# Gathered V rows combined on TensorE: float32 products with a diagonal of the weights

## The chip, the cores and the metric

The kernel runs on one core of one Trainium2 chip. The metric is the device time of one execution in microseconds, as the median of several executions. Activations, weights and results are float32.

## What is computed

One decoder layer: two kinds of self-attention, a cross attention, and then PEER, a layer of product-key experts in which each expert is a single neuron. The change lies in the last part:

```
def peer(xn, w_pq, sub_keys1, sub_keys2, expert_u, expert_v):
    ...
    def one(args):
        x_c, e_c, g_c = args
        u = expert_u[e_c]
        a = jnp.einsum('td,thkd->thk', x_c, u).astype(jnp.float32)
        w = (g_c * jax.nn.gelu(a, approximate=False)).astype(x_c.dtype)
        return jnp.einsum('thk,thkd->td', w, expert_v[e_c])
    ...
h = h + peer(...)
return rms_norm(h, g_final)
```

There are 256 tokens, 8 heads, 16 experts for each token and head, and rows of 2048 float32 numbers. Every token has its own experts. The rows of U are dotted with the token, the dots pass through gelu and the gate, and with these weights the rows of V are summed into the residual `h`.

## The kernel before

Up to about 884 us of the span the kernel works on projections, attention and the product that gives the queries; there TensorE, with splits of float32 numbers into two parts, is the busiest engine. Nothing of that is touched by the change.

The rest of the span is the expert stage. The tokens lie in two tiles of 128 (`t` is 0 or 1), one token to a partition. For every tile there are 8 heads, so the stage makes 16 rounds, counted 0 to 15 ("head" in the code). In a round, for each k of 16:

- GpSimd (line 501) gathers one row of U for each of the 128 tokens into slot k of `expert_rows`: 128 rows of 8 KB, 1 MB in one indirect DMA. Later in the round it gathers the rows of V into the same slot.
- VectorE multiplies the slot with the tokens in `mt_rows` and sums along the row (line 1207, `dots`): one column of `act_in`.
- ScalarE takes gelu of the 16 columns (line 807) and VectorE makes `weight` of them (lines 1215 and 1217).
- VectorE multiplies the V rows in slot k by the weight of their token and adds them to `h` (line 1222, `combine`), over all 2048 columns.

Between `dots` and `combine` of a round VectorE picks the experts of the next round (`route`, lines 1124 to 1177). There are 16 slots. Every use of a slot, by line 1207 or line 1222, counts up `rows_used`, and GpSimd waits for that count before it gathers into the slot again. Its queue is strictly in the order U0 to U15, V0 to V15 of a round, then U0 to U15 of the next. So the V gather of slot k waits for the dot of slot k, and the U gather of the next round waits for the combine of slot k in this one. The first gathers of round 0 wait instead for TensorE and VectorE to be done with the memory under their slots.

At the end of each tile comes the last RMS norm (`norm_of`, lines 1245 to 1256) and two writes of 512 KB to the output for each tile. TensorE has no instruction in the expert stage.

Of the kernel before, what the change touches and what calls it, by code (L numbers as in the profile page):

```python
# [124 lines left out]
def decoder_layer(nc, x, mem, positions, freqs, g_attn, w_in, g_q_a, w_uq, g_kv_a, w_ukv, g_mla_o,  # L125
# [3 lines left out]
    with ctx:  # L129
# [78 lines left out]
        mean = sb("mean", [P, N_COLS])  # L208
        root = sb("root", [P, N_COLS])
        rstd = sb("rstd", [P, N_COLS])  # L210
        mx = sb("mx", [P, 8])
        nmx = sb("nmx", [P, 8])
        den = sb("den", [P, 8])
# [30 lines left out]
        gate_sum = [sb(f"gate_sum{n}", [P, 1]) for n in range(2)]  # L244
        gate_inv = [sb(f"gate_inv{n}", [P, 1]) for n in range(2)]
        counts = sb("counts", [P, TOPK])

        bank = [ctx.enter_context(nc.psum_tensor(f"bank{n}", [P, NCH], F32)) for n in range(8)]

# [30 lines left out]
        rows_used = sem("rows_used")  # L280


        L_in = Linear(w_in, 0, 0)
# [150 lines left out]
        def _(pool):  # L434
# [79 lines left out]
        def _(act):  # L514
# [288 lines left out]
                               accum_out=gate_sum[parity][:, 0:1]).then_inc(gates_ready, 1)  # L803

            def gelu(head):
                act.wait_ge(rows_used, head * 2 * TOPK + TOPK)
# [6 lines left out]
            def head_pairs(a, b):  # L813
                with act.Fori(a, b) as i:
                    for parity in range(2):
                        head_no = 2 * i + parity
                        gelu(head_no)
                        gates(head_no + 1, 1 - parity)
                        stage(head_no + 2)

            head_pairs(0, heads // 4)

            act.wait_ge(residual, 3)
            squares_of(N_OUT, [(h[:, 0, :], scr[:, 0, :])])
            head_pairs(heads // 4, heads // 2 - 1)
            gelu(heads - 2)
            gates(heads - 1, 1)
            gelu(heads - 1)

            act.activation(root[:, N_OUT:N_OUT + 1], mean[:, N_OUT:N_OUT + 1], ACT.Sqrt)  # L830
            act.wait_ge(residual, 4)
            squares_of(N_OUT + 1, [(h[:, 1, 0:D // 2], scr[:, 1, 0:D // 2])])


        @block.vector
        def _(dve):
# [323 lines left out]
            def route_ids(head, parity):  # L1160

                for s in range(2):
                    r.mark(dve.tensor_tensor(hot[s], spot_f[:, s, :].unsqueeze(2).to_broadcast((P, TOPK, TOPK)),
                                             counts[:, :].unsqueeze(1).to_broadcast((P, TOPK, TOPK)), ALU.is_equal))
                r.wait()
                for s in range(2):
                    r.mark(dve.tensor_tensor(hot[s], hot[s],  # L1167
                                             top_f[:, s, :].unsqueeze(1).to_broadcast((P, TOPK, TOPK)), ALU.mult))
                r.wait()
                for s in range(2):  # L1170
                    r.mark(dve.tensor_reduce(chosen[:, s, :], hot[s], AX, ALU.add))
                r.wait()

                if not isinstance(head, int) or head >= 2:
                    dve.wait_ge(rows_used, (head - 1) * 2 * TOPK)
# [5 lines left out]
            def route(head, parity):  # L1181
                route_half(head, 0)
# [20 lines left out]
            def dots(head, t):  # L1203

                for k in range(TOPK):
                    dve.wait_ge(rows_landed[k], 32 * head + 16)
                    dve.tensor_tensor_reduce(expert_rows[:, SLOTS[k], :], expert_rows[:, SLOTS[k], :], mt_rows[:, t, :], 1.0, 0.0,  # L1207
                                             ALU.mult, ALU.add, act_in[:, k:k + 1]).then_inc(rows_used, 1)

            def combine(head, t, parity):  # L1210

                dve.sem_clear(vec_route)
                r = Own(dve, vec_route)
                dve.wait_ge(gates_ready, head + 1)
                r.link(dve.reciprocal(gate_inv[parity][:, :], gate_sum[parity][:, :]))
                dve.wait_ge(activated, head + 1)
                r.link(dve.scalar_tensor_tensor(out=weight, in0=act_out, scalar=gate_inv[parity][:, 0:1],  # L1217
                                                in1=gate[parity][:, :], op0=ALU.mult, op1=ALU.mult))
# [6 lines left out]
            for t in range(T):  # L1225
                first = ROUTER_HEADS * t
                stop = ROUTER_HEADS // 2 - (t == T - 1)

                def pair(i, last=False):
                    for parity in range(2):  # L1230
                        head_no = first + 2 * i + parity
                        dots(head_no, t)
                        if not (last and parity):
                            route(head_no + 1, 1 - parity)
                        combine(head_no, t, parity)

                if t == 0:
                    pair(0)
                with dve.Fori(1 if t == 0 else 0, stop) as i:
                    pair(i)  # L1240
                if t == T - 1:
                    pair(stop, True)

                dve.wait_ge(rows_used, heads // T * (t + 1) * 2 * TOPK)
                dve.sem_inc(residual, 1)
                if t == T - 1:

                    own.link(dve.tensor_tensor_reduce(scr[:, 1, D // 2:D], h[:, t, D // 2:D], h[:, t, D // 2:D], 1.0, 0.0,
                                                      ALU.mult, ALU.add, ssq[:, N_COLS - 1:N_COLS]))
                    dve.wait_ge(squares, NORMS.index(N_OUT + t) + 1)  # L1250
                    own.link(dve.tensor_tensor(ssq[:, N_OUT + t:N_OUT + t + 1], ssq[:, N_OUT + t:N_OUT + t + 1],
                                               ssq[:, N_COLS - 1:N_COLS], ALU.add))
                norm_of(N_OUT + t, [(1, D)])
                dve.wait_ge(gain_landed, 32)
                for a in range(0, D, D // 2):
                    dve.scalar_tensor_tensor(out=mt_rows[:, t, a:a + D // 2], in0=h[:, t, a:a + D // 2],
                                             scalar=rstd[:, N_OUT + t:N_OUT + t + 1], in1=final_gain[:, a:a + D // 2],
                                             op0=ALU.mult, op1=ALU.mult).then_inc(normed, 1)

        @block.tensor  # L1260
        def _(pe):
# [241 lines left out]
                step(kind, j)  # L1503


# [1 line left out]
_NAMES = ['x', 'mem', 'positions', 'freqs', 'g_attn', 'w_in', 'g_q_a', 'w_uq', 'g_kv_a', 'w_ukv', 'g_mla_o',  # L1507
          'g_moba_o', 'w_out', 'g_cross', 'g_mem', 'w_cq', 'w_ck', 'w_cv', 'w_co', 'g_ffn', 'w_pq', 'sub_keys1',
# [26 lines left out]
```

## Time and profile before

| | |
|---|---|
| median of 3 executions | 2240.05 us (2239.01 to 2241.0) |
| span of the profiled execution | 2238.0 us |
| first dot of round 0 | 883.2 us |
| last combine of round 15 ends | about 2230.1 us |
| VectorE busy | 1809.4 us (81%) |
| TensorE busy | 852.8 us (38%), all before 884 us |
| GpSimd busy | 1058.3 us (47%) |
| gathers | 512 of 1 MB, 536.9 MB in all |

In the profile, a row of the timeline gives the start, the duration, the engine, the line, the operation, its tiles, and how many like it follow each other. "idle before" is the time for which the engine stood still ahead of it, with what ended that. A row of windows gives, for a stretch, the busy time of each engine, the granted clock of TensorE (1.00 is full speed), the busy share of the 16 DMA engines, and what they moved. A row of a source line gives minimum, median and maximum of its instructions.

### The profile page before, as it was taken

The numbers are of one execution on the slowest core, as the hardware profiler recorded it, in microseconds if no ns is written. First come the engines' busy times: TensorE is split into PE (matmuls) and PEld (weight loads), VectorE is DVE, ScalarE is ACT, GpSimd is POOL, SyncE is SP. The second block draws the span as 40 slices with busy tenths as digits, with TensorE's granted clock in tenths as the row PEclk, the third lists the DMA queues.
The fourth block names the chain that finished last, engine by engine and source line by source line (L and its number), as shares of the span: only waits on it lengthen the run. The fifth ranks groups of instructions, "written<-read, shape, count | busy, mean of one in ns | idle before, by whom it ended". The sixth has DMA issues, their size and how long they took to land.

```text
span 2238.0 us, 14707 instructions
## 1 busy us (share of the span) xinstructions
PE 852.8 (38%) x3994; PEld 697.2 (31%) x3994; DVE 1809.4 (81%) x2013; ACT 472.7 (21%) x700; POOL 1058.3 (47%) x569
## 2 busy tenths in 40 slices
PE   8999999899999997000000000000000000000000
PEld 6887888678877886000000000000000000000000
DVE  5547545666545565999999999999999999999999
ACT  6435344564533452000000000001000000000000
POOL 2006000200000004787687686685687686686682
PEclk9999999999999999555555555555555555555555
DMA  8664655125543558999999999999999999999994
GB/s 266 191 180 149 212 186 175 56 85 183 176 168 122 185 176 355 422 422 387 386 421 388 392 416 388 389 418 388 363 415 388 393 413 388 394 416 387 394 413 181
DMA packets 148967, 684.11 MB, mean 306 GB/s; under 512 B 12888, under 2 KB 15280, under 8 KB 82864
## 3 DMA queue, kind: packets, MB, share of 16 engines
q0 software_dynamic: 73728, 536.90, 58.6%
q1 hardware_dynamic: 74400, 144.22, 20.2%
q10 hardware_dynamic: 784, 2.30, 0.3%
q8 instruction: 29, 0.48, 0.1%
q14 instruction: 26, 0.21, 0.0%
HBM read 681.28 MB, written 2.10 MB: 305 GB/s over the span
## 4 chain that ended last, share of the span: by engine, by line
DVE 56%; PE 17%; issue 4%; DMA 1%; ACT 0%; DVEq 0%; ACTq 0%; SPq 0%
DVE h L1222 26%; DVE arena L1207 24%; PE bank L1295 5%; PE bank L1293 5%; PE bank L1294 5%; DVE arena L1129 1%; DVE arena L1125 1%; PE bank L1346 1%; DVE arena L1128 1%; DVE arena L1126 1%; DVE arena L1124 1%; PE bank L1353 1%; PE bank L1364 1%; DMA arena<-in_w_pq_dram 1%; DVE arena L1167 1%
## 5 line engine op out<-in xcount | busy, mean ns | idle before, releaser
L501 POOL DMA_INDIRECT arena<-in_expert_u_dram,expert_id x256 | 522.3, 2040 | 701.3 <-PE bank L1295 444.3
L1222 DVE SCALAR_TENSOR_TENSOR h<-arena,h 128x2048 f32<-128x2048 f32 x256 | 602.1, 2352 | 15.3 <-DVE arena L1217 2.5
L887 DVE TENSOR_TENSOR w_lo<-arena,w_hi 128x1024 fp32r<-128x1024 f32 (+1 forms) x266 | 341.5, 1287 | 309.4 <-ACT w_hi L567 308.2
L1207 DVE CUSTOM_DVE_ANT_0 arena<-arena,mt 128x2048 f32<-128x2048 f32 x256 | 567.6, 2285 | 0.0
L501 POOL DMA_INDIRECT arena<-in_expert_v_dram,expert_id x256 | 470.8, 1839 | 95.5 <-issue 76.2
L567 ACT CAST w_hi<-arena 128x1024 fp32r<-128x1024 f32 (+1 forms) x266 | 276.3, 1040 | 347.8 <-PE bank L1295 312.1
L1293 PE MATMUL bank<-w_hi,xt_a_hi 128*128 128x512 f32 (+1 forms) x808 | 315.9, 391 | 4.4 <-DVE w_lo L887 3.4
L1295 PE MATMUL bank<-w_hi,xt_a_lo 128*128 128x512 f32 (+1 forms) x808 | 313.0, 387 | 0.0
L1294 PE MATMUL bank<-w_lo,xt_a_hi 128*128 128x512 f32 (+1 forms) x808 | 312.8, 387 | 0.0
L807 ACT ACTIVATE arena<-arena 128x16 f32<-128x16 f32 x16 | 3.5, 216 | 1084.1 <-DVE arena L1207 1084.1
L1293 PEld LDWEIGHTS bank<-w_hi,xt_a_hi 128*128 128x128 f32 x808 | 152.4, 189 | 37.7 <-issue 6.2
L1295 PEld LDWEIGHTS bank<-w_hi,xt_a_lo 128*128 128x128 f32 x808 | 152.1, 188 | 30.8
L1294 PEld LDWEIGHTS bank<-w_lo,xt_a_hi 128*128 128x128 f32 x808 | 152.3, 188 | 29.6
L1293 PE MATMUL bank<-w_hi,xt_b_hi 128*128 128x512 f32 x256 | 103.1, 403 | 0.0
L1295 PE MATMUL bank<-w_hi,xt_b_lo 128*128 128x512 f32 x256 | 99.9, 390 | 0.0
L1294 PE MATMUL bank<-w_lo,xt_b_hi 128*128 128x512 f32 x256 | 99.7, 389 | 0.0
L360 POOL TENSOR_TENSOR arena<-scr,cos 128x64 f32<-128x64 f32 (+1 forms) x2 | 1.5, 734 | 169.9 <-ACT scr L577 169.3
L360 POOL TENSOR_TENSOR mt<-arena,cos 128x1024 f32<-128x1024 f32 (+1 forms) x3 | 5.9, 1954 | 138.0 <-DVE arena L893 137.6
L1294 PEld LDWEIGHTS bank<-w_lo,xt_b_hi 128*128 128x128 f32 x256 | 48.1, 188 | 10.5 <-issue 1.0
L1293 PEld LDWEIGHTS bank<-w_hi,xt_b_hi 128*128 128x128 f32 x256 | 48.1, 188 | 10.3 <-issue 1.0
L1295 PEld LDWEIGHTS bank<-w_hi,xt_b_lo 128*128 128x128 f32 x256 | 48.1, 188 | 10.3
L872 DVE SCALAR_TENSOR_TENSOR xt_a_lo<-bank,gains,xt_a_hi 128x256 fp32r<-128x256 f32 x70 | 28.6, 476 | 6.6 <-ACT xt_a_hi L552 6.6
(169 smaller groups left out, 853.0 us busy)
## 6 DMA issues: line engine op xcount, KB each, us to landing
arena<-in_w_in_dram SPq DMA_DIRECT2D x56, 512.0 KB, 4.4
arena<-in_w_ck_dram SPq DMA_DIRECT2D x32, 512.0 KB, 4.0
arena<-in_w_cv_dram SPq DMA_DIRECT2D x32, 512.0 KB, 3.6
arena<-in_w_out_dram SPq DMA_DIRECT2D x32, 512.0 KB, 3.6
arena<-in_w_cq_dram SPq DMA_DIRECT2D x32, 512.0 KB, 3.7
arena<-in_w_co_dram SPq DMA_DIRECT2D x32, 512.0 KB, 3.6
arena<-in_w_pq_dram SPq DMA_DIRECT2D x32, 512.0 KB, 3.6
arena<-in_expert_u_dram,expert_id POOLq DMA_INDIRECT x256, 9.2
```

Source lines behind the costliest of these rows:

```text
L501: pool.indirect_dma_start(out=expert_rows[:, SLOTS[k], :], out_offset=None, in_=table[:, :], in_offset=bass.IndirectOffsetOnAxis(ap=expert ...
L567: act.copy(w_parts[0][:, b, :, 0:n], raw[:, b, :, 0:n]).then_inc(split_hi, 1)
L872: ins = dve.scalar_tensor_tensor(out=lo[:, 2 * j + k, :], in0=src[:, k * SEQ:(k + 1) * SEQ], scalar=gains[:, gain + 2 * j + k:gain + 2 * j ...
L887: dve.tensor_tensor(w_parts[1][:, b, :, 0:n], raw[:, b, :, 0:n], w_parts[0][:, b, :, 0:n].bitcast(F32), ALU.subtract).then_inc(split_lo, 1)
L1124: r.link(dve.max(tops[:, 0:8], values))
L1125: r.mark(dve.match_replace(left, tops[:, 0:8], values, LEAST))
L1126: r.mark(dve.max_index(places[:, 0:8], tops[:, 0:8], values))
L1207: dve.tensor_tensor_reduce(expert_rows[:, SLOTS[k], :], expert_rows[:, SLOTS[k], :], mt_rows[:, t, :], 1.0, 0.0, ALU.mult, ALU.add, act_in ...
L1222: dve.scalar_tensor_tensor(out=h[:, t, :], in0=expert_rows[:, SLOTS[k], :], scalar=weight[:, k:k + 1], in1=h[:, t, :], op0=ALU.mult, op1=A ...
L1293: pe.matmul(to, x_hi, w[0][:, k, :], start=(at + k == 0), stop=False)
L1294: pe.matmul(to, x_hi, w[1][:, k, :], start=False, stop=False)
L1295: ins = pe.matmul(to, x_lo, w[0][:, k, :], start=False, stop=(at == len(units) - 1 and k == UB - 1))
```

## The change

`combine` leaves VectorE. The weights of a round are no longer applied to the rows directly: for each k ScalarE makes a 128x128 matrix `diag[:, k, :]` that holds the 128 weights on its diagonal (the identity, each row scaled by its token's weight). TensorE multiplies it with the gathered rows, in four float32 products of 512 columns, and adds the result up in four PSUM banks over all 8 rounds of a tile: banks 0 to 3 for the first tile, 4 to 7 for the second. At the end of a tile VectorE adds the four banks to `h` (`finish`), ScalarE squares each piece, and the norm follows as before. The count `rows_used` is split: `dotted` lets the V gathers go, `combined`, counted by TensorE, lets the U gathers of the next round go. `weights` is now made between the two halves of the routing step.

```
-            def combine(head, t, parity):
-                ...
-                for k in range(TOPK):
-                    dve.wait_ge(rows_landed[k], 32 * head + 32)
-                    dve.wait_ge(rows_used, head * 2 * TOPK + TOPK + k)
-                    dve.scalar_tensor_tensor(out=h[:, t, :], in0=expert_rows[:, SLOTS[k], :], scalar=weight[:, k:k + 1],
-                                             in1=h[:, t, :], op0=ALU.mult, op1=ALU.add).then_inc(rows_used, 1)
+            def combine(head, t, first=False, last=False):
+
+                for k in range(TOPK):
+                    pe.wait_ge(rows_landed[k], 32 * head + 32)
+                    pe.wait_ge(diagonal, head * TOPK + k + 1)
+                    for c in range(CHUNKS):
+                        ins = pe.matmul(bank[CHUNKS * t + c][:, :], diag[:, k, :],
+                                        expert_rows[:, SLOTS[k], c * NCH:(c + 1) * NCH],
+                                        start=(first and k == 0), stop=(last and k == TOPK - 1))
+                        if last and k == TOPK - 1 and c < CHUNKS - 1:
+                            ins.then_inc(summed, 1)
+                    ins.then_inc(combined, 1)
+            def diagonals(head):
+
+                act.wait_ge(weighted, head + 1)
+                if not isinstance(head, int) or head:
+                    act.wait_ge(combined, head * TOPK)
+                for k in range(TOPK):
+                    act.activation(diag[:, k, :], ident[:, :], ACT.Copy,
+                                   scale=weight[:, k:k + 1]).then_inc(diagonal, 1)
-                        if v or not isinstance(head, int) or head:
-
-                            hold(pool, rows_used, head * 2 * TOPK + v * TOPK + k - ROWS + 1, passed)
+                        if v:
+                            hold(pool, dotted, head * TOPK + k + 1, passed)
+                        elif not isinstance(head, int) or head:
+                            hold(pool, combined, (head - 1) * TOPK + k + 1, passed)
+                    else:
+                        route_half(head_no + 1, 0)
+                        weights(head_no, parity)
+                        route_rest(head_no + 1, 1 - parity)
+            def finish(t):
+
+                for c in range(CHUNKS):
+                    if c == CHUNKS - 1:
+                        dve.wait_ge(combined, heads // T * (t + 1) * TOPK)
+                    else:
+                        dve.wait_ge(summed, (CHUNKS - 1) * t + c + 1)
+                    at = slice(c * NCH, (c + 1) * NCH)
+                    dve.tensor_tensor(h[:, t, at], h[:, t, at], bank[CHUNKS * t + c][:, :], ALU.add).then_inc(residual, 1)
```

On VectorE, around the end of a round in the program before, `weight` (line 1217) comes behind the whole routing step, and the combines behind it:

```order
L1171 TENSOR_REDUCE arena<-arena 128x16
L1176 TENSOR_SCALAR neg_best1<-arena 128x1 [waits vec_route]
L1177 SCALAR_TENSOR_TENSOR expert_id1<-arena 128x16
L1212 ISA [waits vec_route]
L1215 RECIPROCAL gate_inv0<-gate_sum0 128x1 [waits gates_ready]
L1217 SCALAR_TENSOR_TENSOR arena<-arena,gate_inv0,gate0 128x16 [waits activated,vec_route]
L1222 SCALAR_TENSOR_TENSOR h<-arena,h 128x2048 [waits rows_used,rows_landed0,vec_route]
L1222 SCALAR_TENSOR_TENSOR h<-arena,h 128x2048 [waits rows_used,rows_landed1]
```

At the same place in the changed program, `weight` (line 1241) stands behind the first half of the routing step only:

```order
L1231 ISA arena 128x1
L1160 ISA
L1149 MAX arena<-arena 128x8 [waits half_staged]
L1150 MATCH_REPLACE arena<-arena 128x128 [waits vec_route]
L1151 MAX_INDEX arena<-arena 128x8
L1153 MAX arena<-arena 128x8 [waits vec_route]
L1154 MAX_INDEX arena<-arena 128x8 [waits vec_route]
L1237 RECIPROCAL gate_inv0<-gate_sum0 128x1 [waits gates_ready,vec_route]
L1241 SCALAR_TENSOR_TENSOR arena<-arena,gate_inv0,gate0 128x16 [waits activated,vec_route]
```

No instruction of 2048 columns follows the weight any more; the next such one on VectorE is the first dot of the next round.

On ScalarE, in the changed program, the sixteen diagonals stand between the gelu of a round (line 811) and the gate of the next (line 806):

```order
L811 ACT_TABLE_LOAD
L811 ACTIVATE arena<-arena 128x16 [waits dotted]
L819 ACTIVATE diag<-ident,arena 128x128 [waits combined,weighted]
L819 ACTIVATE diag<-ident,arena 128x128 x15
L806 ACT_TABLE_LOAD
```

The rows of line 819 are new; before, the gelu (line 807) and the gate (line 802) followed each other directly.

## Rows read from the trace of the kernel before

**Rows 1.** The page: busy time of the engines; DMA share in 40 slices.

```profile
PE 852.8 (38%) x3994; PEld 697.2 (31%) x3994; DVE 1809.4 (81%) x2013; ACT 472.7 (21%) x700; POOL 1058.3 (47%) x569
...
DMA  8664655125543558999999999999999999999994
```

**Rows 2.** The timeline of VectorE, one round from its first dot on.

```profile
1305.73 2.29 DVE L1207 CUSTOM_DVE_ANT_0 arena<-arena,mt 128x2048 f32<-128x2048 f32 x1
...
1341.13 0.29 DVE L1124 MAX8 arena<-arena 128x8 f32<-128x128 f32 x1
...
1342.84 0.30 DVE L1124 MAX8 arena<-arena 128x8 f32<-128x128 f32 x1
...
1351.83 38.16 DVE L1222 SCALAR_TENSOR_TENSOR h<-arena,h 128x2048 f32<-128x2048 f32 x16 [0.21 <-DVE arena L1217]
1389.91 2.28 DVE L1207 CUSTOM_DVE_ANT_0 arena<-arena,mt 128x2048 f32<-128x2048 f32 x1
```

**Rows 3.** The timeline of GpSimd in the same round, at its end.

```profile
1340.11 1.91 POOL L501 DMA_INDIRECT arena<-in_expert_v_dram,expert_id  x1 [0.30 <-issue]
1342.32 0.93 POOL L501 DMA_INDIRECT arena<-in_expert_v_dram,expert_id  x1 [0.30 <-issue]
1355.00 2.38 POOL L501 DMA_INDIRECT arena<-in_expert_u_dram,expert_id  x1 [11.74 <-DVE h L1222]
```

**Rows 4.** Windows in that round: PE busy, clock, DMA share, GB/s.

```profile
1346.00:1352.00 6.00, 0.00 (x0) 0.50 1.02 425
1352.00:1358.00 6.00, 0.00 (x0) 0.50 0.51 213
```

**Rows 5.** Windows: PE, PEld, DVE, ACT, POOL busy, clock, DMA share, GB/s.

```profile
875.00:880.00 5.00, 4.05 (x21) 3.11 (x20) 0.75 (x1) 0.69 (x1) 1.47 (x2) 1.00 1.00 418
...
890.00:900.00 10.00, 0.00 (x0) 0.00 (x0) 10.00 (x9) 0.00 (x0) 8.48 (x6) 0.50 1.01 422
```

**Rows 6.** Source line 501, the gathers: from issue to landing.

```profile
DMA to landing us min/median/max: 6.5/10.2/19.4
```

**Rows 7.** The timeline of VectorE in round 0: first dot, and what follows the last.

```profile
883.22 2.30 DVE L1207 CUSTOM_DVE_ANT_0 arena<-arena,mt 128x2048 f32<-128x2048 f32 x1
...
918.63 0.29 DVE L1124 MAX8 arena<-arena 128x8 f32<-128x128 f32 x1
```

**Rows 8.** The timeline of TensorE: two float32 products of 512 columns.

```profile
628.82 1.88 PE L1364 MATMUL bank<-arena 128*128 128x512 f32 x4
630.14 0.79 PE L1293 MATMUL bank<-w_hi,xt_b_hi 128*128 128x512 f32 x1
```

**Rows 9.** Source line 1364, the same products: durations in ns.

```profile
L1364 PEld LDWEIGHTS bank<-arena x32: 187/189/192, 628.6 to 696.6; 128*128 128x128 f32 x32
L1364 PE MATMUL bank<-arena x32: 590/592/595, 628.8 to 697.0; 128*128 128x512 f32 x32
```

**Rows 10.** Windows of TensorE in attention: busy, granted clock, DMA share, GB/s.

```profile
412.00:414.00 2.00, 2.00 (x6) 0.50 0.00 0
...
416.00:418.00 2.00, 2.00 (x11) 0.50 0.00 0
418.00:420.00 2.00, 2.00 (x10) 1.00 0.00 0
```

**Rows 11.** Windows in attention: PE, PEld, DVE, ACT, POOL busy, clock, DMA.

```profile
430.00:440.00 10.00, 8.81 (x55) 6.34 (x53) 7.39 (x25) 7.09 (x26) 0.00 (x0) 1.00 0.00 0
```

**Rows 12.** The timeline of TensorE at half clock: products of split parts.

```profile
405.44 0.63 PE L1294 MATMUL bank<-w_lo,xt_a_hi 128*128 128x512 f32 x1
405.87 0.63 PE L1295 MATMUL bank<-w_hi,xt_a_lo 128*128 128x512 f32 x1
```

**Rows 13.** Groups of ScalarE and VectorE by line and form: busy us, mean ns.

```profile
L739 ACT ACTIVATE arena<-bank,rden 128x128 f32<-128x128 f32 x6 | 1.9, 363 | 7.5 <-issue 7.5
...
L902 DVE TENSOR_TENSOR h<-h,bank 128x512 f32<-128x512 f32 x8 | 5.1, 684 | 1.4 <-PE bank L1295 1.4
```

**Rows 14.** The timeline of the tail: last dot, last combines, mean.

```profile
2187.98 2.29 DVE L1207 CUSTOM_DVE_ANT_0 arena<-arena,mt 128x2048 f32<-128x2048 f32 x1
...
2190.90 39.18 DVE L1222 SCALAR_TENSOR_TENSOR h<-arena,h 128x2048 f32<-128x2048 f32 x16
...
2231.74 0.15 DVE L844 TENSOR_SCALAR mean<-ssq 128x1 f32<-128x1 f32 x1
```

**Rows 15.** The page, DMA issues: the writes of the output.

```profile
out_dram<-mt SPq DMA_DIRECT2D x4, 512.0 KB, 4.7
```

More of the change, by code:

```diff
@@ L210, in decoder_layer @@
         rstd = sb("rstd", [P, N_COLS])
+        out_ssq = sb("out_ssq", [P, T * CHUNKS])
         mx = sb("mx", [P, 8])
@@ L246, in decoder_layer @@
         counts = sb("counts", [P, TOPK])
+        diag = sb("diag", [P, TOPK, P])
         bank = [ctx.enter_context(nc.psum_tensor(f"bank{n}", [P, NCH], F32)) for n in range(8)]
@@ L279, in decoder_layer @@
         rows_landed = [sem(f"rows_landed{n}") for n in range(ROWS)]
-        rows_used = sem("rows_used")
+        dotted, weighted, diagonal = sem("dotted"), sem("weighted"), sem("diagonal")
+        combined, summed = sem("combined"), sem("summed")
         L_in = Linear(w_in, 0, 0)
@@ L811, in _, with head_pair, out_squares @@
             stage(1)
[L813 to L825, printed above, removed]
+            def head_pair(i):
+                for parity in range(2):
+                    head_no = 2 * i + parity
+                    gelu(head_no)
+                    diagonals(head_no)
+                    gates(head_no + 1, 1 - parity)
+                    stage(head_no + 2)
+            head_pair(0)
+            with act.Fori(1, heads // 4 + 1) as i:
+                head_pair(i)
+            def out_squares(t):
+                for c in range(CHUNKS):
+                    act.wait_ge(residual, 3 + CHUNKS * t + c)
+                    ins = act.activation(scr[:, t, c * NCH:(c + 1) * NCH], h[:, t, c * NCH:(c + 1) * NCH], ACT.Square,
+                                         accum_out=out_ssq[:, CHUNKS * t + c:CHUNKS * t + c + 1])
+                ins.then_inc(squares, 1)
+                root_of(N_OUT + t, 1)
+            out_squares(0)
+            with act.Fori(heads // 4 + 1, heads // 2 - 1) as i:
+                head_pair(i)
             gelu(heads - 2)
+            diagonals(heads - 2)
             gates(heads - 1, 1)
             gelu(heads - 1)
+            diagonals(heads - 1)
             act.activation(root[:, N_OUT:N_OUT + 1], mean[:, N_OUT:N_OUT + 1], ACT.Sqrt)
-            act.wait_ge(residual, 4)
-            squares_of(N_OUT + 1, [(h[:, 1, 0:D // 2], scr[:, 1, 0:D // 2])])
+            out_squares(1)
         @block.vector
@@ L1174, in route_ids @@
                 if not isinstance(head, int) or head >= 2:
-                    dve.wait_ge(rows_used, (head - 1) * 2 * TOPK)
+                    dve.wait_ge(combined, (head - 1) * TOPK)
                 r.mark(dve.tensor_scalar(neg_best[parity][:, :], best[:, 0:1], -1.0, None, ALU.mult))
@@ L1179, in route_ids, with route_rest @@
                 dve.sem_inc(routed, 1)
-            def route(head, parity):
-                route_half(head, 0)
+            def route_rest(head, parity):
                 route_half(head, 1)
@@ L1207, in dots, with weights @@
                     dve.tensor_tensor_reduce(expert_rows[:, SLOTS[k], :], expert_rows[:, SLOTS[k], :], mt_rows[:, t, :], 1.0, 0.0,
-                                             ALU.mult, ALU.add, act_in[:, k:k + 1]).then_inc(rows_used, 1)
-            def combine(head, t, parity):
-                dve.sem_clear(vec_route)
-                r = Own(dve, vec_route)
+                                             ALU.mult, ALU.add, act_in[:, k:k + 1]).then_inc(dotted, 1)
+            def weights(head, parity):
@@ L1214, in combine @@
                 dve.wait_ge(gates_ready, head + 1)
                 r.link(dve.reciprocal(gate_inv[parity][:, :], gate_sum[parity][:, :]))
+                if not isinstance(head, int) or head:
+                    dve.wait_ge(diagonal, head * TOPK)
                 dve.wait_ge(activated, head + 1)
-                r.link(dve.scalar_tensor_tensor(out=weight, in0=act_out, scalar=gate_inv[parity][:, 0:1],
-                                                in1=gate[parity][:, :], op0=ALU.mult, op1=ALU.mult))
@@ L1219, in combine @@
-                for k in range(TOPK):
-                    dve.wait_ge(rows_landed[k], 32 * head + 32)
-                    dve.wait_ge(rows_used, head * 2 * TOPK + TOPK + k)
-                    dve.scalar_tensor_tensor(out=h[:, t, :], in0=expert_rows[:, SLOTS[k], :], scalar=weight[:, k:k + 1],
-                                             in1=h[:, t, :], op0=ALU.mult, op1=ALU.add).then_inc(rows_used, 1)
[L1225 to L1252, printed above, removed]
@@ new lines, in weights, with pair @@
+                dve.scalar_tensor_tensor(out=weight, in0=act_out, scalar=gate_inv[parity][:, 0:1],
+                                         in1=gate[parity][:, :], op0=ALU.mult, op1=ALU.mult).then_inc(weighted, 1)
+            def pair(i, t, last=False):
+                for parity in range(2):
+                    head_no = 2 * i + parity
+                    dots(head_no, t)
+                    if last and parity:
+                        dve.sem_clear(vec_route)
+                        r.n = 0
+                        weights(head_no, parity)
+                    else:
+                        route_half(head_no + 1, 0)
+                        weights(head_no, parity)
+                        route_rest(head_no + 1, 1 - parity)
@@ new lines, in finish @@
+            def finish(t):
[6 more added lines that the diff above has]
+                    dve.tensor_tensor(h[:, t, at], h[:, t, at], bank[CHUNKS * t + c][:, :], ALU.add).then_inc(residual, 1)
+                dve.wait_ge(squares, NORMS.index(N_OUT + t) + 1)
+                own.link(dve.tensor_reduce(ssq[:, N_OUT + t:N_OUT + t + 1], out_ssq[:, CHUNKS * t:CHUNKS * (t + 1)], AX,
+                                           ALU.add))
@@ L1258, in _ @@
                                              op0=ALU.mult, op1=ALU.mult).then_inc(normed, 1)
+            pair(0, 0)
+            with dve.Fori(1, heads // 4) as i:
+                pair(i, 0)
+            pair(heads // 4, 1)
+            finish(0)
+            with dve.Fori(heads // 4 + 1, heads // 2 - 1) as i:
+                pair(i, 1)
+            pair(heads // 2 - 1, 1, True)
+            finish(1)
         @block.tensor
@@ L1503, in _ @@
                 step(kind, j)
+            def combine(head, t, first=False, last=False):
+                for k in range(TOPK):
+                    pe.wait_ge(rows_landed[k], 32 * head + 32)
+                    pe.wait_ge(diagonal, head * TOPK + k + 1)
+                    for c in range(CHUNKS):
+                        ins = pe.matmul(bank[CHUNKS * t + c][:, :], diag[:, k, :],
[4 more added lines that the diff above has]
+                    ins.then_inc(combined, 1)
+            chunks_out(pe, L_pq.c0 + CHUNKS)
+            groups_out(pe, n_groups)
+            for t in range(T):
+                head0 = ROUTER_HEADS * t
+                combine(head0, t, first=True)
+                with pe.Fori(head0 + 1, head0 + ROUTER_HEADS - 1) as i:
+                    combine(i, t)
+                combine(head0 + ROUTER_HEADS - 1, t, last=True)
 _NAMES = ['x', 'mem', 'positions', 'freqs', 'g_attn', 'w_in', 'g_q_a', 'w_uq', 'g_kv_a', 'w_ukv', 'g_mla_o',
```

2 lines of the change are left out of this document (1 added, 1 removed).

## The prediction

> **What bounds the kernel now.** I read the page first. VectorE is busy for 1809 of 2238 us, and the DMA share stands at 9 tenths or more through the whole expert stage, so two resources are nearly full there [rows 1]. Which of them sets the pace shows in the timeline of one round. VectorE runs without a gap: 16 dots from 1305.7 to 1341.1, that is 2.21 us each; routing to 1351.8; 16 combines in 38.2 us, 2.39 us each; the next round's first dot starts at 1389.9 [rows 2]. Round time: 1389.9 - 1305.7 = **84.2 us**, all of it VectorE work. VectorE sets the end now.
>
> The DMA engines are right behind. A round gathers 32 MB-sized pieces, 32 x 1.0486 MB = 33.6 MB. While they are fed they move 421 to 425 GB/s; once in the round the rate falls to half for a window of 6 us [rows 4, 5]. That is where GpSimd waited 11.7 us for the first combine before it could issue the next U gather [rows 3]. At 421 GB/s a gather takes 2.49 us and a round 33.6 / 0.421 = **79.7 us**. So however much is taken from VectorE, the round can fall by no more than about 4.5 us unless the DMA itself gets faster.
>
> **The change part by part.** I write E for the moment at which the last dot of a round ends.
>
> *VectorE* loses 38.2 us per round. What stays is 16 x 2.21 = 35.4 us of dots and some 10.7 us of routing, 46 us of 79.7: it no longer bounds, and dots wait for U rows. The end of a tile, with its added four banks at 0.68 us each [rows 13], fits in this idle time for the first tile.
>
> *ScalarE* gains 16 diagonals of 128x128. The nearest row is a scaled activation of that size, 0.36 us [rows 13]: 5.8 us per round, and TensorE needs only the first of them to start. The rest hide under TensorE.
>
> *TensorE* gets 4 float32 products of 512 columns for each k. Such a product is two records in the trace. Four records (two products) last 1.88 us with the last lasting 0.592, so they start (1.88 - 0.59) / 3 = 0.43 us apart [rows 8, 9]; their weight loads of 0.19 us lie under them. One k costs 8 x 0.43 = **3.43 us**, a round 54.9 us at full clock. That is more than one gather (2.49 us), so once started TensorE is always behind the landings of V and has no gap inside a round. Between two rounds it is idle for some 20 us. The trace shows what follows an idle stretch: the granted clock stands at 0.50, busy, in three windows from 412 to 418 us, and at 1.00 from 418 on [rows 10]. I charge each round with 6 us at half clock, so **3 us** extra; from below this is 0.
>
> The Trainium skill, TensorE: Matmul & The Clock Gate, section "HAM oscillation", says that bursts of products separated by DMA waits each start at the low clock. The rows just named agree with that, and by the page alone the same charge would be due in every round.
>
> *When TensorE starts.* After E come the first routing half, 1.7 us [rows 2], `weight`, about 0.5, a diagonal, 0.4, and the handing over and a weight load, 0.4: E + 3.0. Last product of the round: E + 3.0 + 3 + 54.9 + 0.2 = E + 61.1.
>
> *Who waits for that.* GpSimd's U gathers of the next round, slot by slot. Slot 15 is let go at E + 61.1, issued 0.3 later, and lands at the earliest 6.5 us after its issue [rows 6]: E + 67.9. The DMA cannot deliver it sooner than a full round after its predecessor, which landed at E - 2.3: E + 77.4. So in steady state TensorE's chain is **9.5 us early** and the DMA sets the pace. The V gathers behind them in GpSimd's strict queue have their dots done by then. GpSimd itself needs 1.24 us for a gather when VectorE is quiet and one VectorE instruction's time (2.2 us) when it is not [rows 3]; both are under 2.49.
>
> *Round 0 is different*, since its first gathers were issued early and the DMA is ahead. Dots of round 0 run 883.2 to 918.7 [rows 7], unchanged, so E0 = 918.7. TensorE's chain gives the last U row of round 1 at 918.7 + 67.9 = 986.6, and E1 = 986.6 + 2.3 = **988.9**. Fourteen rounds at 79.7 follow, and the first tile's output, 2 x 512 KB, is 2.5 us more for a DMA that is now the bound [rows 15]: E15 = 988.9 + 1115.8 + 2.5 = **2107.2**. Before, it was 2190.3 [rows 14]: 83 us earlier.
>
> *The tail gives some of it back.* The last combines ended 2230.1 before, 39.8 after E15. Now no routing stands ahead, so TensorE starts at E15 + 1.3 and ends 3 + 54.9 + 0.2 later: E15 + 59.4 = 2166.6. From there to the end it was 7.9 us; now the last bank's addition (0.68) and a square of 512 columns stand in place of a half-row square, which I put at 0.3 more: 8.2. Span: 2166.6 + 8.2 = **2174.8**. The median of the runs lies 2 us above the profiled span, so **2177 us**: a gain of 83.1 less 19.9 us.
>
> The bounds: the DMA rate, 418 to 425 GB/s when fed [rows 4, 5], moves 14 rounds by +8 to -11 us. Without the clock's cost the two exposed bursts give 6 us less.
>
> **The rivals.**
>
> *A. TensorE stays at half clock* (slower side). For it: its clock has stood at 0.50 for the whole expert stage, it comes to each round from idleness, and most entries of its stationary matrix are zero. At 0.50 instead of 1.00 I take twice the time, 0.86 us for a float32 record: the split parts, one pass of 512 columns, start 0.43 us apart at that clock [rows 12], which is what the slower float32 record needs at full clock. A k then costs 6.86 us and a round 109.8. Then each round is 3.0 + 109.8 + 0.3 + 6.5 + 2.3 = 121.9 us, E15 = 918.7 + 15 x 121.9 = 2747, and the span 2747 + 1.3 + 109.8 + 8.2 = 2866. Against it: in attention, where its work is float32 products and transposes and it is busy 88% of the time, the clock stays at 1.00 [rows 11], and it rose there while such work ran.
>
> *B. A k costs more than the pass says* (slower side). TensorE must wait for two counts for each k, and every product loads its weights anew. The point of decision: above 4.0 us per k TensorE's chain, 15.3 + 16x us, becomes the round, and E15 = 918.7 + 15 x (15.3 + 16x); the span passes 2238 at x = 4.2 us. If the weight loads (8 x 0.19 us) were not hidden, x = 4.95 and the span is 1160.9 + 256 x 4.95 = 2428. Against it: the four records in [rows 8] have four different loads and still start 0.43 apart.
>
> *C. The DMA still runs dry once a round.* Before, half of 6 us was lost [rows 4]. If a gap of 3 us stays, since GpSimd's first U gather still waits for the first k of the combine, 14 rounds lose 42: 2219. Against it: that first k is now done about E + 10 (it was E + 13), and the V gathers then in the queue keep the DMA busy to E + 37.
>
> *D. The DMA gets faster* when VectorE leaves it alone. Each per cent of rate is 0.8 us per round and 11 us in all; three per cent above the fed windows gives 2177 - 34 = 2143. Nothing in the rows goes above 425 GB/s, with VectorE busy or with TensorE [rows 4, 5]. The Trainium skill, DMA: Bandwidth & Descriptors, section "Anatomy of one DMA", gives bytes / 436e9 for the moving part; by that figure alone the span would shrink by another 36 us or so, and the trace shows 3% less than it.
>
> *E. The change frees nothing* because something that I don't see keeps the 84.2 us: 2240 + 20 for the tail, so about 2260.
>
> **How the numbers follow.** The DMA-bound forecast gets 0.70; A 0.06, B 0.07, C 0.09, D 0.05, E 0.03. The likeliest is 2177, its own range 2160 to 2195. To hold 8 in 10 the range reaches over C and to the lower bound of the rate: 2150 to 2222. About 0.2% (4.5 us) is what a measurement of this kernel can tell from no change. Faster by more: forecast, C, D and a few cases at the edge of B, 0.84; within: 0.03; slower: A, E and most of B, 0.13.
>
> **What would show it.** In the profile of the changed kernel: the DMA share at 1.0 with 420 GB/s or so through the stage, with no window at half; VectorE waiting for gathers ahead of its dots, with dots 2.49 us apart; TensorE's products 0.43 us apart and its granted clock at 0.50 at the start of each burst and 1.00 for the rest; rounds of 79.7 us from the second on, and the first near 70; GpSimd's U gathers released by TensorE every 3.4 us; last product some 60 us after the last dot. Wrong would be: products 0.86 us apart (A), or rounds longer than 80 us with GpSimd waiting for TensorE while the DMA share dips (B, C).

## The result and the profile after

| | before | changed |
|---|---|---|
| median | 2240.2 us (2239.01 to 2241.0) | 2177.45 us (2173.47 to 2180.9) |
| ratio to before | | 0.9719, interval 0.9705 to 0.9733 |
| span of the profiled execution | 2238.0 us | 2176.8 us |

The gain is 2.8%. The page of the changed kernel, to be read against [rows 1]:

```profile
PE 1771.2 (81%) x6042; PEld 1099.2 (50%) x6042; DVE 1232.3 (57%) x1764; ACT 551.5 (25%) x968; POOL 791.5 (36%) x569
...
DMA  8664655215543556999999999999999999999994
GB/s 267 192 187 151 205 189 176 87 39 186 188 156 119 184 183 241 422 380 401 422 421 421 422 423 422 422 422 422 422 422 422 422 422 422 422 422 422 422 422 183
...
L1538 PE MATMUL bank<-arena,diag 128*128 128x512 f32 x2048 | 916.8, 611 | 367.8 <-ACT diag L819 367.8
L1231 DVE CUSTOM_DVE_ANT_0 arena<-arena,mt 128x2048 f32<-128x2048 f32 x256 | 585.8, 2292 | 479.2 <-DMA arena<-in_expert_u_dram,expert_id 478.3
```

VectorE fell from 1809 to 1232 us of work, TensorE gained 917. The two are now the wrong engines to look at: the row that matters is GB/s. From the fourth slice of the expert stage on it reads 421 to 423 with no dip, up to the last slice (183), which holds the tail; the two low slices, 380 and 401, are round 1 and the start of round 2. VectorE, which works without a gap in [rows 2], stands idle for 478 us ahead of its dots, and the profile names the U gathers as what ended it.

Round by round, the gelu on ScalarE starts 0.1 us after the last dot, so its starts mark the rounds (the timeline of ScalarE; in square brackets the idle time before):

```profile
919.46 0.22 ACT L811 ACTIVATE arena<-arena 128x16 f32<-128x16 f32 x1 [31.35 <-DVE arena L1231]
989.59 0.22 ACT L811 ACTIVATE arena<-arena 128x16 f32<-128x16 f32 x1 [58.12 <-DVE arena L1231]
1071.15 0.21 ACT L811 ACTIVATE arena<-arena 128x16 f32<-128x16 f32 x1 [69.54 <-DVE arena L1231]
1150.66 0.22 ACT L811 ACTIVATE arena<-arena 128x16 f32<-128x16 f32 x1 [67.22 <-DVE arena L1231]
...
1628.10 0.22 ACT L811 ACTIVATE arena<-arena 128x16 f32<-128x16 f32 x1 [67.48 <-DVE arena L1231]
1710.96 0.22 ACT L811 ACTIVATE arena<-arena 128x16 f32<-128x16 f32 x1 [66.23 <-DVE arena L1231]
1791.46 0.22 ACT L811 ACTIVATE arena<-arena 128x16 f32<-128x16 f32 x1 [68.21 <-DVE arena L1231]
...
2110.55 0.22 ACT L811 ACTIVATE arena<-arena 128x16 f32<-128x16 f32 x1 [68.69 <-DVE arena L1231]
```

The first round takes 70.1 us, the second 81.6, an ordinary one 79.5, where [rows 2] show 84.2. The round from 1628.1 takes 82.9: the first tile's output is written there, issued at 1644.6 and landed within 10.3 us. The one after it takes 80.5, with no such write in it.

The bursts of TensorE (its timeline; 128 records are the 64 products of a round):

```profile
922.06 57.97 PE L1538 MATMUL bank<-arena,diag 128*128 128x512 f32 x128 [37.88 <-ACT diag L819]
992.10 57.11 PE L1538 MATMUL bank<-arena,diag 128*128 128x512 f32 x128 [12.07 <-ACT diag L819]
1073.93 57.15 PE L1538 MATMUL bank<-arena,diag 128*128 128x512 f32 x128 [24.72 <-ACT diag L819]
...
2111.73 57.06 PE L1538 MATMUL bank<-arena,diag 128*128 128x512 f32 x128 [21.75 <-ACT diag L819]
```

Windows at the start of the first burst (PE busy, granted clock, DMA share, GB/s):

```profile
922.00:924.00 2.00, 1.94 (x3) 0.50 1.00 418
924.00:926.00 2.00, 2.00 (x4) 0.50 1.03 430
926.00:928.00 2.00, 2.00 (x4) 0.57 0.99 414
928.00:930.00 2.00, 2.00 (x6) 1.00 1.03 422
```

The engine comes from 38 us of idleness, works at half clock for about 6 us, and then stays at 1.00.

And the windows of one round in the middle (PE, PEld, DVE, ACT, POOL busy, clock, DMA share, GB/s), which answer to [rows 4]:

```profile
1312.00:1318.00 6.00, 5.24 (x8) 2.37 (x9) 5.33 (x24) 5.68 (x17) 4.47 (x6) 0.60 1.00 418
1318.00:1324.00 6.00, 6.00 (x16) 2.65 (x15) 2.10 (x8) 2.37 (x5) 4.48 (x6) 1.00 1.01 419
1324.00:1330.00 6.00, 6.00 (x16) 2.65 (x15) 0.00 (x0) 0.00 (x0) 1.95 (x3) 1.00 1.03 429
...
1372.00:1378.00 6.00, 0.00 (x0) 0.00 (x0) 5.45 (x7) 0.00 (x0) 5.32 (x3) 0.74 1.00 418
```

The window at half rate is gone. Nothing has taken its place: of the fifteen windows from 1300 to 1390 us none is below 418 GB/s.

The chain of waits needs care here. For the stretch of that round it goes through TensorE's burst and one gather:

```profile
1312.76 57.22 PE bank L1538 x128
...
1370.77 16.45 DMA arena<-in_expert_u_dram,expert_id
```

So the chain puts most of the round on TensorE. But the gather that TensorE released last took 16.45 us to land, and the quickest gather before the change landed 6.5 us after its issue [rows 6]. I take the ten microseconds between the two as time spent in line behind other gathers, which the run with fewer bytes below bears out. That is slack of TensorE, which a chain of last releases cannot show.

### The profile page after: what moved, and what is told of

It reads as the page before. It is cut to its first block, busy times and chain, and to the rows that moved or that the text cites. A ratio compares the mean times of both kernels' runs of the same rounds, so it can differ in the third digit from the quotient of the medians.

```text
span 2176.8 us, 18762 instructions
## 1 busy us (share of the span) xinstructions
PE 1771.2 (81%) x6042; PEld 1099.2 (50%) x6042; DVE 1232.3 (57%) x1764; ACT 551.5 (25%) x968; POOL 791.5 (36%) x569
## 3 DMA queue, kind: packets, MB, share of 16 engines
q0 software_dynamic: 73728, 536.90, 59.4%
## 4 chain that ended last, share of the span: by engine, by line
PE 58%; DMA 13%; DVE 4%; issue 2%; ACT 1%; POOL 0%; DVEq 0%; POOLq 0%; ACTq 0%; SPq 0%
PE bank L1538 41%; DMA arena<-in_expert_u_dram,expert_id 12%; PE bank L1321 5%; PE bank L1319 5%; PE bank L1320 5%; DVE arena L1231 2%; PE bank L1372 1%; PE bank L1379 1%; PE bank L1390 1%; DMA arena<-in_w_pq_dram 1%; PE bank L1398 0%; ACT diag L819 0%; POOL arena L505 0%; DVE arena L1150 0%; DVE arena L1154 0%
## 5 line engine op out<-in xcount | busy, mean ns | idle before, releaser
L1538 PE MATMUL bank<-arena,diag 128*128 128x512 f32 x2048 | 916.8, 611 | 367.8 <-ACT diag L819 367.8
L1231 DVE CUSTOM_DVE_ANT_0 arena<-arena,mt 128x2048 f32<-128x2048 f32 x256 | 585.8, 2292 | 479.2 <-DMA arena<-in_expert_u_dram,expert_id 478.3
L1538 PEld LDWEIGHTS bank<-arena,diag 128*128 128x128 f32 x2048 | 401.0, 197 | 883.0 <-issue 608.5
L505 POOL DMA_INDIRECT arena<-in_expert_u_dram,expert_id x256 | 341.0, 1332 | 911.7 <-PE bank L1321 446.0
L505 POOL DMA_INDIRECT arena<-in_expert_v_dram,expert_id x256 | 385.3, 1505 | 78.0 <-issue 78.0
L819 ACT ACTIVATE diag<-ident,arena 128x128 f32<-128x128 f32 x256 | 76.5, 387 | 30.3 <-DVE arena L1241 30.3
L1319 PEld LDWEIGHTS bank<-w_hi,xt_b_hi 128*128 128x128 f32 x256 | 48.1, 188 | 10.3 <-issue 1.0
```

The source lines that it names most:

```text
L505: pool.indirect_dma_start(out=expert_rows[:, SLOTS[k], :], out_offset=None, in_=table[:, :], in_offset=bass.IndirectOffsetOnAxis(ap=expert ...
L819: act.activation(diag[:, k, :], ident[:, :], ACT.Copy, scale=weight[:, k:k + 1]).then_inc(diagonal, 1)
L1319: pe.matmul(to, x_hi, w[0][:, k, :], start=(at + k == 0), stop=False)
L1538: ins = pe.matmul(bank[CHUNKS * t + c][:, :], diag[:, k, :], expert_rows[:, SLOTS[k], c * NCH:(c + 1) * NCH], start=(first and k == 0), st ...
```

## The experiments

**One product more for each k.** Two sizes, 256 and 512 columns, to measure that slack from TensorE's side.

```
                     for c in range(CHUNKS):
+                        if c == 1 and not (last and k == TOPK - 1):
+                            pe.matmul(bank[CHUNKS * t][:, 0:256], diag[:, k, :],
+                                      expert_rows[:, SLOTS[k], 0:256], start=False, stop=False)
```

> The changed kernel with one more float32 product of 256 columns for each k, a repeat of part of the first one (so those 256 columns of V are added twice). TensorE's time per k goes from 3.43 to 3.86 us, 6.8 us more per round. My theory (the DMA sets the rounds from the second on, and TensorE's chain has 9.5 us to spare in each): only the first round and the tail pay, 2 x 6.8 = 13.7 us, so about 2191 us; the DMA share stays at 1.0 in the middle rounds. Rival (TensorE is the bound of the rounds, or its slack is under 6.8 us): up to 16 x 6.8 = 109 us more, 2286 us.

Measured: 2191.92 us (2186.48 to 2193.32), ratio to before 0.9775 (0.9759 to 0.9792). 14.5 us more where 13.7 were expected, not 109. The windows of 900 us in the middle, the changed kernel and this one (PE, PEld, DVE, ACT, POOL busy, clock, DMA share, GB/s):

```profile
1100.00:2000.00 900.00, 650.21 (x1456) 284.54 (x1455) 519.31 (x797) 94.88 (x252) 508.06 (x358) 0.86 1.01 422
```

```profile
1100.00:2000.00 900.00, 726.91 (x1809) 353.75 (x1808) 511.93 (x791) 94.87 (x252) 477.41 (x357) 0.90 1.01 420
```

77 us more work of TensorE in 900, at the same DMA rate within half a per cent. The fourteen rounds after the first take 80.1 us in the mean in both kernels; the first is 7.1 us longer and the tail 7.2.

> As the one before, with a repeated product of all 512 columns: 4.29 us per k, 13.7 us more per round. My theory: this is beyond the point at 4.0 us per k where TensorE's chain becomes the round. A round is then 15.3 + 16 x 4.29 = 83.9 us instead of 79.8, and the time 2177 + 13.7 (first round) + 14 x 4.1 + 13.7 (tail) = 2262 us, slower than before the change. If the slack were much larger than 9.5 us (the V landings or the GpSimd queue set the round in another way), only 27 us more: 2205 us.

Measured: 2247.7 us (2247.57 to 2249.15), ratio to before 1.0037 (1.0023 to 1.0051): 70 us more than the changed kernel, and a loss against the kernel before. Two marks of this run and windows between two bursts (PE busy, clock, DMA share, GB/s):

```profile
1332.49 0.22 ACT L811 ACTIVATE arena<-arena 128x16 f32<-128x16 f32 x1 [72.00 <-DVE arena L1231]
1415.94 0.22 ACT L811 ACTIVATE arena<-arena 128x16 f32<-128x16 f32 x1 [71.23 <-DVE arena L1231]
```

```profile
1318.00:1324.00 6.00, 4.64 (x11) 1.00 0.90 332
1324.00:1330.00 6.00, 0.00 (x0) 0.57 0.70 233
```

The round is 83.4 us (the mean of fifteen as well: 916.11 to 2167.12), and now the DMA runs short between bursts. Rival B's point of decision lies between 3.86 and 4.29 us per k, as worked out (4.0). The 14 us that the expectation was too high are 0.5 us per round in the chain's constant, some 7 us, an expert stage that began 3.3 us earlier in this run (its first mark is at 916.11), and a tail 1.3 us shorter than added up. The rest is that the 2177 us, to which the expectation added, hold some 4 us of rounds longer than 79.8 (80.1 in the mean), which do not come on top where TensorE sets the round.

**The weights made late.** One line moved, which undoes the placement of `weights`:

```
                         route_half(head_no + 1, 0)
-                        weights(head_no, parity)
                         route_rest(head_no + 1, 1 - parity)
+                        weights(head_no, parity)
```

> The changed kernel with the weights of a round made behind the whole routing step, as before the change, instead of between its halves. TensorE starts each burst but the last some 9 us later. My theory: the slack of 9.5 us per round just swallows it in the middle rounds; the first round pays 9 us, the last has no routing and pays nothing: 2186 us. Rival (the start of TensorE is on the path in every round, so placing the weights early is what makes the gain): 15 x 9 = 135 us more, 2312 us.

Measured: 2188.62 us (2187.88 to 2189.53), ratio to before 0.9769 (0.9753 to 0.9786), 11 us more than the changed kernel. Its bursts (timeline of TensorE):

```profile
927.04 57.42 PE L1538 MATMUL bank<-arena,diag 128*128 128x512 f32 x128 [46.03 <-ACT diag L819]
1005.58 57.42 PE L1538 MATMUL bank<-arena,diag 128*128 128x512 f32 x128 [21.12 <-ACT diag L819]
...
1246.36 58.19 PE L1538 MATMUL bank<-arena,diag 128*128 128x512 f32 x128 [22.62 <-ACT diag L819]
1325.86 57.70 PE L1538 MATMUL bank<-arena,diag 128*128 128x512 f32 x128 [21.31 <-ACT diag L819]
```

The first two bursts are 78.5 us apart instead of 70.0, the last two shown 79.5 as before. Over the fourteen rounds after the first the mean is 80.3 us against 80.1 in the changed kernel, with single rounds of up to 2.6 us more than 79.5 that are not there in the changed kernel, so the slack only just holds. From the first mark to the end this run is 12.9 us longer; its expert stage began 3.2 us earlier. The early placement of the weights is worth some 11 to 13 us in the whole kernel and not 9 us per round.

**TensorE kept busy ahead of the exposed bursts.**

```
+            def warm(b, count):
+                pe.wait_ge(dotted, count)
+                for _ in range(12):
+                    pe.matmul(bank[b][:, :], ident[:, :], mt_rows[:, T - 1, 0:NCH], start=True, stop=True)
```

> The changed kernel with 12 float32 products of the identity, into a bank that nothing reads then, ahead of the first and of the last burst, from the eleventh dot of these rounds on, so that TensorE is busy until the burst starts. My theory (each burst pays about 3 us for 6 us at half clock, and only the first and the last burst are exposed): 2 x 3 = 6 us less, 2171 us, with the first products of both bursts 0.43 us apart. Rival (what I took for the clock's cost is another start-up cost, or the added products run over into the burst): no gain, or some us slower.

Measured: 2172.0 us (2170.36 to 2174.14), ratio to before 0.9698 (0.9682 to 0.9714): 5.5 us less, 6 expected. This interval overlaps that of the changed kernel, so the times alone do not settle it; the traces show it. From the first mark to the end the profiled run is 5.8 us shorter, 3.6 of it in the first round and 1.9 in the tail (its expert stage also began 2.5 us earlier, which is no effect of the products). The first and the last burst, against 57.97 and 57.06 us in the changed kernel:

```profile
919.60 55.17 PE L1538 MATMUL bank<-arena,diag 128*128 128x512 f32 x128 [1.22 <-ACT diag L819]
...
2105.36 55.17 PE L1538 MATMUL bank<-arena,diag 128*128 128x512 f32 x128 [0.16 <-ACT diag L819]
```

So a burst without the clock's cost takes 55.17 us, and the clock costs 2.8 us in the first and 1.9 in the last. Over the sixteen bursts of the changed kernel the mean is 57.3, a cost of 2.1 us.

**Half the bytes of V, after and before.** To ask directly whether bytes set the round:

```
-                            out=expert_rows[:, SLOTS[k], :], out_offset=None, in_=table[:, :],
+                            out=expert_rows[:, SLOTS[k], 0:(D // 2 if v else D)], out_offset=None,
+                            in_=table.rearrange("e (a n) -> (e a) n", a=2) if v else table[:, :],
```

> The changed kernel with V gathers of half a row (4 KB for each token, from other experts' memory), so that the DMA of a round is 24 instead of 32 full pieces; all other work is as before, on rows that are not the right ones. My theory (DMA sets the rounds): the DMA would need 59.7 us, so TensorE's chain takes over, which the first round and the run with added products put at 69.9 us: about 919 + 15 x 69.9 + 66.4 = 2034 us. Rival (something other than the DMA's bytes sets 79.5 us, such as GpSimd's issue): no change, 2177 us.

Measured: 2037.72 us (2033.68 to 2042.78), ratio to before 0.9094 (0.9077 to 0.9111). Two marks in the middle of its rounds and a window of 800 us:

```profile
1902.00 0.21 ACT L812 ACTIVATE arena<-arena 128x16 f32<-128x16 f32 x1 [58.58 <-DVE arena L1232]
1972.00 0.21 ACT L812 ACTIVATE arena<-arena 128x16 f32<-128x16 f32 x1 [58.16 <-DVE arena L1232]
```

```profile
1100.00:1900.00 800.00, 648.92 (x1448) 283.26 (x1446) 526.74 (x807) 94.90 (x252) 486.38 (x361) 0.90 0.93 357
```

This round is 70.0 us, the mean of all fifteen 70.3, against 70.1 for the first round of the changed kernel, which TensorE's chain sets: that chain now sets them all. The gathers show it too. The median time from issue to landing of the U gathers (the two pages, the changed kernel first) falls by two thirds:

```profile
arena<-in_expert_u_dram,expert_id POOLq DMA_INDIRECT x256, 22.6
```

```profile
arena<-in_expert_u_dram,expert_id POOLq DMA_INDIRECT x256, 7.9
```

The U gathers hardly queue any more, and the DMA's rate falls to 357 GB/s since it waits for TensorE. GpSimd still issues 512 gathers, so their issue cannot have set 79.5 us. The busy share of the DMA is still 0.93 here: it says little of how much room is left, and the rate says more.

> The same cut of the V gathers in the kernel before the change. My theory (VectorE sets its rounds of 84.2 us, and the window in which the DMA ran half dry cost nothing): no change, 2240 us. Rival (the DMA was already part of the bound there): up to 60 us less.

Measured: 2240.29 us, ratio to before 1.0 (0.9991 to 1.0009). A quarter of the gathered bytes was taken out of the old kernel and nothing moved. The same cut is worth 140 us after the change. The bound has changed hands, from VectorE to the DMA.

**TensorE with half of its products.**

```
-                    for c in range(CHUNKS):
+                    for c in range(CHUNKS if (first and k == 0) or (last and k == TOPK - 1) else 2):
```

> The changed kernel with TensorE multiplying only half of the columns of V (two products for each k instead of four; the other two banks get only the first and the last k), 1.72 us per k. My theory: rounds from the second on stay at 79.5 us, since the DMA sets them. The first round is no longer held up by TensorE (E1 near 980 instead of 989) and the last burst follows the landings of V, E15 + 37.5 + 1.7 instead of E15 + 58: about 10 and 19 us less, 2148 us. Rival (a faster TensorE shortens every round, or TensorE waiting between landings falls to half clock and stays as late as now): 2100 us or less, or 2170 us and more.

Measured: 2154.14 us (2152.45 to 2155.06), ratio to before 0.9616 (0.9601 to 0.9631). 23 us less, 29 expected: the first round is 6.8 us shorter and the tail 17.3, where 10 and 19 were expected. E1 came at 983.0 in a run with E0 at 919.7, where the expectation had 980, the second round took 79.9 us, and the thirteen after it 80.0 in the mean, with the output's writes among them, as in the changed kernel. Halving TensorE's work gains only at the two ends, and less than a third of what the rival wanted.

**A version that shares the exposed bursts.** It computes everything. A semaphore `added` counts VectorE's additions; the core of it:

```
+        BY_DVE = {0: (3, 7, 11, 14), ROUTER_HEADS * T - 1: (1, 3, 5, 7, 9, 11, 13, 14)}
...
+                for k in by_dve(head):
+                    dve.wait_ge(weighted, head + 1)
+                    dve.wait_ge(rows_landed[k], 32 * head + 32)
...
+                    dve.scalar_tensor_tensor(out=h[:, t, :], in0=expert_rows[:, SLOTS[k], :], scalar=weight[:, k:k + 1],
+                                             in1=h[:, t, :], op0=ALU.mult, op1=ALU.add).then_inc(added, 1)
...
-                for k in range(TOPK):
+                own_k = [k for k in range(TOPK) if k not in by_dve(head)]
+                for k in own_k:
```

> A version that does all the work: the two exposed bursts are shared. In round 0 VectorE, idle then, combines 4 of the 16 k's (3, 7, 11, 14) into h as before the change, in round 15 it combines 8 (1, 3, 5, 7, 9, 11, 13, 14), and TensorE takes the others; rounds 1 to 14 are as in the changed kernel. My theory (only these two bursts stand on the path): E1 9 us earlier, since the DMA then sets round 1 as well, and the last product at E15 + 41 instead of E15 + 58: 2177 - 9 - 17 = 2151 us, 4% under the kernel before. Rival (the pieces of TensorE's burst that wait for landings run at half clock, or VectorE's additions of 2048 columns hold up GpSimd's gathers): 2160 us or more.

Measured: 2155.49 us (2153.61 to 2157.71), ratio to before 0.9626 (0.9613 to 0.964). The DMA no longer falls behind in round 1: its windows from 920 to 1020 us read 420 to 423 GB/s, where the changed kernel had 316 and 374 between 960 and 1000. The first round is 6.7 us shorter where 9 were expected, and the last product ends 42.9 us after E15 where 41 were; these are 4.2 of the 4.5 us by which the expectation was too low. In the tail one piece came out long (timeline of TensorE):

```profile
2131.07 3.70 PE L1565 MATMUL bank<-arena,diag 128*128 128x512 f32 x8 [1.28 <-DMA arena<-in_expert_v_dram,expert_id]
2138.46 5.40 PE L1565 MATMUL bank<-arena,diag 128*128 128x512 f32 x8 [3.68 <-DMA arena<-in_expert_v_dram,expert_id]
```

After pauses of 1.3 us a k takes 3.70 us, after one of 3.7 us 5.40.

> The shared version with another division of round 15: VectorE combines 1, 3, 5, 7, 9, 11, 12, 14 and TensorE the others, so that TensorE has k = 13 to do shortly before k = 15. In the shared version it stood idle for 3.68 us ahead of k = 15, and those eight records then took 5.40 us instead of 3.70, with a granted clock of 0.72 in that window. My theory (the idle stretch cost the clock, and this the 1.7 us): the last eight records take 3.7 us and the time falls by 1.7 us to 2154 us. Rival (the 5.4 us come from VectorE reading the banks while TensorE writes its last products): still 5.4 us, and no gain.

Measured: 2152.23 us (2151.21 to 2155.62), ratio to before **0.9613** (0.9599 to 0.9626), the lowest of the versions that compute everything; its interval overlaps that of the version before it. The step from the one to the other is thus not settled by the times. In the trace the pause was not removed but moved ahead of k = 13 (timeline of TensorE, and windows with PE busy, clock, DMA share, GB/s):

```profile
2133.64 8.83 PE L1565 MATMUL bank<-arena,diag 128*128 128x512 f32 x16 [3.73 <-DMA arena<-in_expert_v_dram,expert_id]
```

```profile
2134.00:2136.00 2.00, 2.00 (x3) 0.50 0.07 29
2136.00:2138.00 2.00, 2.00 (x4) 0.70 0.06 25
2138.00:2140.00 2.00, 2.00 (x6) 1.00 0.00 0
2140.00:2142.00 2.00, 2.00 (x6) 1.00 0.00 0
```

The clock fell there too, and was back at 1.00 for k = 15, though VectorE read the finished banks from 2140.0 on. So it is the pause that costs the clock and not the reading of the banks, and the last product ends at 2142.5 instead of 2143.9.

## Why the prediction held, and where it missed

- **Which resource takes over.** DMA-bound rounds were forecast at 79.7 us and measured at 79.5, which is 33.6 MB at 422 GB/s. Shown from three sides: more work for TensorE costs nothing in the rounds after the first up to a point, less of it gains nothing there, and fewer bytes shorten them.
- **TensorE's cost.** Products 0.43 us apart, 3.43 per k: the burst without the clock's cost is 55.17 us, forecast 54.9 and 0.2. Rival B falls: the weight loads stay hidden (GpSimd is released every 3.43 us), but its point of decision was real and near, since 25% more products make the kernel 0.4% slower than before. (The chance of 0.84 for a gain is the forecast, C and D alone; nothing of B is in it, though the prediction says so.)
- **The clock.** Rival A falls: the clock rose in every burst. The charge of 3 us was too high for most: 2.8 in the first burst, 1.9 in the last, 2.1 in the mean. The Trainium skill, TensorE: Matmul & The Clock Gate, section "HAM oscillation", has this pattern of bursts that each start at the low clock, and the trace agrees in all sixteen.
- **The first round.** E1 at 989.5 (forecast 988.9), the round 70.1 (70.2).
- **The tail.** TensorE ends 58 us after the last dot of round 15 (59.4 forecast), and the rest takes 8.0 us (8.2).
- **The steps that missed.** E15 came at 2110.4 instead of 2107.2. Two terms were mis-sized: the round after the first was taken at 79.7 and took 81.6, since the DMA, starved through round 1, was not yet full when that round's last dot ended (365 GB/s from 986 to 988 us, 332 from 988 to 990). Where it was not starved, in the run with half of TensorE's products and in the shared version, the second round took 79.9 and 80.0. And the writes of the first tile's output were put at 2.5 us, while their round was 3.4 longer. The first dot was 0.7 us later in this run; three more rounds were 0.4, 1.0 and 1.0 us long, at 422 GB/s, and no run shows why; and the thirteen rounds after the second give 0.2 us each back. The tail was 1.3 us shorter than worked out, so the span missed by 2.0 us (2176.8 for 2174.8). The median lies 0.7 us above it and not 2 as before, and that is why the median itself was hit to half a microsecond. That closeness is luck, errors that cancelled; what the runs bear out is the mechanism.
- **Rival C** (a dry stretch of the DMA in each round) falls: it is in no round of the changed kernel from the third on. It returns when TensorE needs 4.29 us per k.
- **Rival D** (faster DMA): 422 GB/s with VectorE working a little over half of the time and TensorE most of it, the same as before with VectorE always busy. The Trainium skill's 436 GB/s (DMA: Bandwidth & Descriptors, section "Anatomy of one DMA") was not reached in any long window of these runs.
- **Rival E** falls with them.

## What to carry to other kernels

When the bound engine is relieved, work out the next resource's own time per round first: here 38 of 84 us came off VectorE and the round fell by under 5, because the bytes of a round already took the DMA 79.5 of those 84 us. An engine that takes work over can be much slower than the one that gave it up, 3.43 us per k for TensorE against 2.39 for VectorE, and still win in the middle, as long as its chain has slack; the price falls due at the two ends, where nothing hides it, and there the old way can be kept for a part of the work. Read slack from how long the last released transfer lay in its queue, not from the chain of last releases.

## What the runs showed that was not expected

- How quickly a pause costs TensorE's clock: in the shared versions pauses of 1.3 us left it at 1.00, while ones of 3.7 us were followed by 0.50, and eight records took 5.40 us instead of 3.70. In the first shared version the clock read 1.00 through the pause, 0.82 from 2138 to 2140 us and 0.50 only from 2140 on, when TensorE had been at work again since 2138.46.
- The issue of a gather on GpSimd has two prices. Behind back-to-back dots of 2048 columns it lasts 1.91 us [rows 3]. In the changed kernel it lasts 2.18 us while dots run (from 1689.7 to 1711.7, for example) and 0.94 once they have ended, and its median is 0.94 us for U and 1.04 for V. GpSimd's busy time fell from 1058 to 792 us with the same 512 gathers, and its issue never was the bound.
- Taking a quarter of the gathered bytes out of the kernel before changed its time by nothing beyond an interval of 0.1% to either side, although the page gave its DMA nine tenths or more. With a quarter less to move, the page of that run still gives the DMA six to nine tenths of its time.
